# Expert loop written out, down weights issued by ScalarE, first token rows transposed earlier

### What is the reference?

```python
def swiglu(h, wg, wu, wd):
    return (jax.nn.silu(h @ wg) * (h @ wu)) @ wd
...
    top_idx, top_w = route(xt, w_router, router_bias)      # 8 of 64 experts a token
    routed = routed_experts(xt, top_idx, top_w.astype(xt.dtype), w_e_gate, w_e_up, w_e_down)
    shared = swiglu(xt, w_s_gate, w_s_up, w_s_down)
    return (routed + shared).reshape(B, S, D)
```

### What does the change do?

The loop of the experts is gone: all 64 are written out on every engine. The DMA of each down weight from expert 4 on moves from SyncE to ScalarE, between the two halves of the scaled result. The buffers for gathered rows are cleared one at a time, each ahead of its gather. The transposes of expert 0's rows stand ahead of the last shared down product, and wait for the ScalarE-emptied banks alone; VectorE does its part of them before the last shared addition. In expert 0, VectorE makes the slots of expert 4 between the two halves of the low weights.

```diff
-UNROLL = 20
-TURNS = 2
+ROWS_KEPT = 20
...
     def run_experts(eng, step):
-        turn[0] = 0
-        for e in range(AHEAD):
-            step(e, e, first=e == 0)
-        with eng.Fori(0, TURNS) as i:
-            turn[0] = i
-            for n in range(AHEAD, AHEAD + UNROLL):
-                step(i * UNROLL + n, n)
-        turn[0] = TURNS
-        for e in range(AHEAD + TURNS * UNROLL, E):
-            step(e, e - TURNS * UNROLL, last=e == E - 1)
+        for e in range(E):
+            step(e, e, first=e == 0, last=e == E - 1)
...
-        def load_next(e, n):
+        for e in range(E - GU_SLOTS):
             sp.wait_ge(gu_summed, e + 1)
-            load_gu(e + GU_SLOTS, gu_slot(n), gu_loaded[gu_slot(n)])
-            sp.wait_ge(down_summed, (e + 1) * 2)
-            load_d(e + SLOTS, (n + 2) % SLOTS, d_loaded[(n + 2) % SLOTS])
+            load_gu(e + GU_SLOTS, gu_slot(e), gu_loaded[gu_slot(e)])
...
         for e in range(AHEAD):
-            if e == 2:
-                for i in (2, 3):
-                    pool.memset(xg[i][:, :], 0.0).then_inc(xg_clear, 1)
-                pool.wait_ge(xg_clear, 4)
+            if e:
+                pool.memset(xg[e][:, :], 0.0).then_inc(xg_clear, 1)
+            pool.wait_ge(xg_clear, e + 1)
             gather_e(e, e)
...
             for j in range(2):
                 act.wait_ge(down_summed, e * 2 + (1 + j))
+                if j == 1 and e + SLOTS < E:
+                    s = (n + 2) % SLOTS
+                    act.dma_start(Wd[s], w_rows(a["w_e_down"][0][e + SLOTS])).then_inc(d_loaded[s], 16)
                 act.activation(y[n % 2][0:CAP, j * 512:(j + 1) * 512], bank[5 + j][0:CAP, :], ACT.Copy,
...
         shared_add(2)
-        shared_add(3)
...
             if not last:
                 gu_rest(e + 1, n + 1, 0)
+                if first:
+                    make_slots(e + AHEAD, n + AHEAD)
                 gu_rest(e + 1, n + 1, 1)
...
         transpose_x(0, 0)
+        shared_add(3)
         run_experts(dve, expert)
...
         shared_down(2)
-        shared_down(3)
-        pe.wait_ge(s_emptied, len(FILLS_S))
-        pe.wait_ge(v_emptied, len(FILLS_V))
...
             pe.wait_ge(h_made, e + 1)
-            if not first:
+            if first:
+                pe.wait_ge(v_emptied, len(FILLS_V))
+            else:
                 pe.wait_ge(hT_lo_made, e)
...
+        pe.wait_ge(s_emptied, len(FILLS_S))
         tokens_e(0, 0)
+        shared_down(3)
         run_experts(pe, expert)
```

More of the change, by code:

```diff
@@ L238, in build @@
     y_last_lo = at("y_last_lo", 172, D, dt=F32R)
-    idx_u = at("idx_u", 181.75, UNROLL, dt=U32)
-    w_slot = at("w_slot", 182, UNROLL)
+    idx_u = at("idx_u", 181.75, ROWS_KEPT, dt=U32)
+    w_slot = at("w_slot", 182, ROWS_KEPT)
     tab = at("tab", 192.5, TB, E, COLS, dt=BF16)
@@ L404, in gu_slot, with gu_count @@
         return (2, 3, 0, 1, 4)[n % GU_SLOTS]
-    def gu_count(turn, n):
-        return turn * (UNROLL // GU_SLOTS * 32) + (n // GU_SLOTS + 1) * 32
+    def gu_count(e):
+        return (e // GU_SLOTS + 1) * 32
     def gu_hi(n, j):
@@ L439, in y_free @@
         return (e - (n % 2)) * 8
-    turn = [0]
     def run_experts(eng, step):
-        turn[0] = 0
-        for e in range(AHEAD):
-            step(e, e, first=e == 0)
-        with eng.Fori(0, TURNS) as i:
-            turn[0] = i
-            for n in range(AHEAD, AHEAD + UNROLL):
-                step(i * UNROLL + n, n)
-        turn[0] = TURNS
-        for e in range(AHEAD + TURNS * UNROLL, E):
-            step(e, e - TURNS * UNROLL, last=e == E - 1)
+        for e in range(E):
+            step(e, e, first=e == 0, last=e == E - 1)
     block = ctx.enter_context(nc.Block())
@@ L643, in _ @@
         pool.wait_ge(v_filled, NO_V["gu", TB - 1] + 1)
-        for i in range(2):
-            pool.memset(xg[i][:, :], 0.0).then_inc(xg_clear, 1)
-        pool.wait_ge(xg_clear, 2)
+        pool.memset(xg[0][:, :], 0.0).then_inc(xg_clear, 1)
         pool.wait_ge(x1_stored, 16 * TB)
@@ L670, in gather_e @@
                 pool.wait_ge(xgT_summed, e * 2 - 6)
-            gather(n % 4, n % UNROLL, gathered[n % 4])
+            gather(n % 4, n % ROWS_KEPT, gathered[n % 4])
         def scatter_e(e, n, first=False):
@@ L677, in scatter_e @@
                 pool.wait_ge(scattered[n % 2], y_free(e, n))
-            scatter(n % 2, n % UNROLL, scattered[n % 2])
+            scatter(n % 2, n % ROWS_KEPT, scattered[n % 2])
         pool.wait_ge(y_cleared, TB * 16)
         for e in range(AHEAD):
-            if e == 2:
-                for i in (2, 3):
-                    pool.memset(xg[i][:, :], 0.0).then_inc(xg_clear, 1)
-                pool.wait_ge(xg_clear, 4)
+            if e:
+                pool.memset(xg[e][:, :], 0.0).then_inc(xg_clear, 1)
+            pool.wait_ge(xg_clear, e + 1)
             gather_e(e, e)
@@ L946, in finish_y @@
                 act.wait_ge(down_summed, e * 2 + (1 + j))
+                if j == 1 and e + SLOTS < E:
+                    s = (n + 2) % SLOTS
+                    act.dma_start(Wd[s], w_rows(a["w_e_down"][0][e + SLOTS])).then_inc(d_loaded[s], 16)
                 act.activation(y[n % 2][0:CAP, j * 512:(j + 1) * 512], bank[5 + j][0:CAP, :], ACT.Copy,
-                               scale=slot_weight(n % UNROLL)).then_inc(y_made, 1)
+                               scale=slot_weight(n % ROWS_KEPT)).then_inc(y_made, 1)
         def transpose_x(e, n):
@@ L955, in round_gu @@
         def round_gu(e, n):
-            act.wait_ge(gu_loaded[gu_slot(n)], gu_count(turn[0], n))
+            act.wait_ge(gu_loaded[gu_slot(n)], gu_count(e))
             if isinstance(e, int) and e < 3:
@@ L996, in _ @@
             act.wait_ge(down_summed, 2 * E - 1 + j)
-            act.activation(y_last_hi[0:CAP, cols], bank[5 + j][0:CAP, :], ACT.Copy, scale=slot_weight((E - 1) % UNROLL)).then_inc(last_his, 1)
+            act.activation(y_last_hi[0:CAP, cols], bank[5 + j][0:CAP, :], ACT.Copy, scale=slot_weight((E - 1) % ROWS_KEPT)).then_inc(last_his, 1)
         act.wait_ge(over["shift"], 1)
@@ L1423, in make_indices @@
             dve.wait_ge(idx_summed, e - (AHEAD - 1))
-            indices(n % UNROLL, idx_made)
+            indices(n % ROWS_KEPT, idx_made)
         def expert(e, n, first=False, last=False):
@@ L1431, in expert @@
             if last:
-                dve.tensor_copy(idx_f[0:CAP, :], idx_u[0:CAP, n % UNROLL:n % UNROLL + 1]).then_inc(picks_made, 1)
+                dve.tensor_copy(idx_f[0:CAP, :], idx_u[0:CAP, n % ROWS_KEPT:n % ROWS_KEPT + 1]).then_inc(picks_made, 1)
                 dve.wait_ge(tables, 8)
@@ L1446, in expert @@
                 transpose_x(e + 1, n + 1)
-            if not tail:
+            if not first and not tail:
                 make_slots(e + AHEAD, n + AHEAD)
@@ L1465, in _ @@
             dve.wait_ge(last_his, j + 1)
-            dve.scalar_tensor_tensor(y_last_lo[0:CAP, cols], bank[5 + j][0:CAP, :], slot_weight((E - 1) % UNROLL),
+            dve.scalar_tensor_tensor(y_last_lo[0:CAP, cols], bank[5 + j][0:CAP, :], slot_weight((E - 1) % ROWS_KEPT),
                                      y_last_hi[0:CAP, cols], ALU.mult, ALU.subtract).then_inc(last_los, 1)
```

### What did one profiled run look like?

The page is one execution under the profiler, slowest core; times in us unless marked ns, Lnnn a source line. Parts: engine busy times, 40 slices in busy tenths (PEclk is TensorE's granted clock), DMA queues, the critical chain, the costliest instruction groups (busy, mean ns, idle before and its releaser), DMA issues.

```text
span 985.7 us, 13198 instructions
## 1 busy us (share of the span) xinstructions
PE 924.8 (94%) x4354; PEld 677.6 (69%) x4354; DVE 802.4 (81%) x1257; ACT 656.9 (67%) x854; POOL 324.4 (33%) x190
## 2 busy tenths in 40 slices
PE   6999989889999999999999799999999999999991
PEld 2666865558655677777777577777777777777760
DVE  0459977657855899899989689999989999999868
ACT  2355255732214788888888588888878888888852
POOL 1217442000004243434344234434343434344320
PEclk9999999989999999999999899999999999999996
DMA  9431003431495799999999989999999999999954
GB/s 349 187 109 63 0 1 140 161 139 44 187 359 204 259 360 367 368 371 361 366 361 362 363 298 357 366 362 372 363 362 363 360 364 372 356 364 371 315 169 173
DMA packets 52456, 275.23 MB, mean 279 GB/s; under 512 B 10434, under 2 KB 11202, under 8 KB 26528
## 3 DMA queue, kind: packets, MB, share of 16 engines
q1 hardware_dynamic: 35280, 234.96, 61.5%
q0 software_dynamic: 15360, 37.50, 15.2%
q10 hardware_dynamic: 1744, 1.86, 0.6%
HBM read 257.77 MB, written 33.18 MB: 295 GB/s over the span
## 4 chain that ended last, share of the span: by engine, by line
PE 79%; DVE 11%; DMA 5%; issue 2%; ACT 2%; SPq 0%; ACTq 0%; POOLq 0%; DVEq 0%
PE bank L1529 71%; PE bank L1534 8%; DMA W<-in_w_e_up 3%; DVE sel L1139 2%; DVE top L1133 2%; DVE lg L1183 1%; DVE w_lo L1395 1%; DMA y_rows<-y,idx_u 1%; DMA rel<-in_rel_bias 1%; DVE lg L1180 1%; DVE sh_acc L1504 0%; ACT lg L837 0%; DVE yr L1509 0%; ACT w_hi L922 0%; DMA yr<-y_rows 0%
## 5 line engine op out<-in xcount | busy, mean ns | idle before, releaser
L1395 DVE TENSOR_TENSOR w_lo<-W,w_hi 128x2048 fp32r<-128x2048 f32 x104 | 238.2, 2293 | 53.8 <-ACT w_hi L922 52.1
L922 ACT ACTIVATE w_hi<-W 128x2048 fp32r<-128x2048 f32 x104 | 199.0, 1915 | 49.1 <-PE bank L1529 39.1
L661 POOL DMA_INDIRECT y_rows<-y,idx_u x63 | 102.6, 1629 | 358.2 <-ACT y L947 351.7
L1529 PE MATMUL bank<-w_hi,xgT_hi 128*96 128x512 f32 x512 | 208.1, 407 | 8.1 <-issue 6.5
L1529 PE MATMUL bank<-w_hi,xgT_lo 128*96 128x512 f32 x512 | 204.4, 399 | 0.0
L655 POOL DMA_INDIRECT xg<-x_rows,idx_u x64 | 153.0, 2391 | 42.2 <-DVE idx_u L1346 22.1
L1529 PE MATMUL bank<-w_lo,xgT_hi 128*96 128x512 f32 x416 | 164.3, 395 | 0.0
L1452 DVE TENSOR_TENSOR w_lo<-W,w_hi 128x2048 fp32r<-128x2048 f32 x63 | 144.4, 2292 | 1.2 <-ACT w_hi L981 0.5
L981 ACT ACTIVATE w_hi<-W 128x2048 fp32r<-128x2048 f32 x63 | 120.4, 1912 | 0.0
L1529 PEld LDWEIGHTS bank<-w_hi,xgT_hi 128*96 128x96 f32 x512 | 84.3, 165 | 41.8 <-issue 7.0
L1529 PEld LDWEIGHTS bank<-w_hi,xgT_lo 128*96 128x96 f32 x512 | 83.4, 163 | 36.7 <-issue 0.3
(11 more groups left out here) (241 smaller groups left out, 1479.5 us busy)
## 6 DMA issues: line engine op xcount, KB each, us to landing
W<-in_w_e_down SPq DMA_DIRECT2D x64, 1024.0 KB, 13.5
W<-in_w_e_gate SPq DMA_DIRECT2D x52, 1024.0 KB, 12.3
W<-in_w_e_up SPq DMA_DIRECT2D x52, 1024.0 KB, 18.3
fifth<-in_w_e_gate SPq DMA_DIRECT2D x12, 1024.0 KB, 12.5
fifth<-in_w_e_up SPq DMA_DIRECT2D x12, 1024.0 KB, 18.3
w_chan<-in_w_chan SPq DMA_DIRECT2D x4, 1024.0 KB, 26.5
w_out_sb<-in_w_out SPq DMA_DIRECT2D x2, 2048.0 KB, 9.0
yr<-y_rows SPq DMA_DIRECT2D x8, 512.0 KB, 5.3
```

The lines of the kernel that those rows point to most:

```text
L661: pool.indirect_dma_start(out=y_dram[buf][:, :], out_offset=bass.IndirectOffsetOnAxis(ap=idx_u[0:CAP, ibuf:ibuf + 1], axis=0), in_=y[buf][ ...
L922: act.activation(gu_hi(n, j), half(Wgu[gu_slot(n)], j), ACT.Copy).then_inc(gu_his, 1)
L1395: dve.tensor_tensor(half(Wgu_lo[s], j), half(Wgu[s], j), gu_hi(n, j), ALU.subtract).then_inc(gu_los, 1)
L1529: return pe.matmul(dst, lhsT, rhs, start=start, stop=stop)
```

### What were the times without the change?

| what | value |
|---|---|
| device time, median of 3 | 988.13 us (984.51 to 992.05) |
| the profiled execution | 987.51 us, its span 985.7 us |
| TensorE busy (PE) | 924.8 us, 94% |
| VectorE busy (DVE) | 802.4 us, 81% |
| ScalarE busy (ACT) | 656.9 us, 67% |
| DMA, 400 to 500 us (in the loop) | share 1.02, 366 GB/s |
| DMA, 300 to 320 us (shared expert to expert 0) | share 0.59, 207 GB/s |
| ScalarE in 400 to 500 us | 83.34 us busy |
| ScalarE waiting for an up weight's DMA, 880 to 960 us | 2.9 us in 3 waits |
| issue of one down weight's DMA on SyncE, median | 333 ns |

### What happened to the run time?

New time over old: 0.9922, so faster.

The changed kernel takes 981.45 us (median of 9 runs, 978.22 to 984.77), the kernel before 988.67 us (median of 9, 984.51 to 992.05): a ratio of 0.9922, 95% interval 0.9905 to 0.9939, so 0.8% faster. The forecast was 975 us in a range of 966 to 984.

What follows compares the result with a forecast made beforehand. TensorE was taken to bound the experts, with the DMA engines already full and setting the pace once the lead is used up: 988 - 19.7 - 1 + 9 - 1 = 975 us, range 966 to 984.

Steps and rivals of the forecast that it cites:

- The DMA engines are already full, and part of the gain comes back: Experts written out: DMA needs 10.0 us an expert where TensorE takes 9.63, so 30 x 0.3 = 9 us come back.
- The lead of the loads pays for the gap: Up weights' loads: their lead lets TensorE run at 9.63 us for about the first 30 experts, then DMA's pace holds.
- The turn of the loop costs 6.49 us of issue, the loop 0.33 us an expert: Loop of 40 experts: writing them out removes 13.2 us and the turn, 19.7 us, all on the path.
- The earlier transposes remove at most 1 or 2 us: Start of the experts: little gain, since the gathered rows have hardly landed by then; counted as 1 us.
- A queue of its own moves the same bytes; it may bring 1 us: Down weights' loads: overlap of three queues may raise the DMA rate a little; counted as 1 us.
- the forecast's way to no gain: Experts: three queues leave gate and up too small a share, every expert keeps 9.96 us, only the turn is saved; 984 us.
- ScalarE's issue: Issuing down weights costs ScalarE some 0.33 us of the 1.7 us it has free in each expert, off the path.

### Why was the prediction right or wrong?

**The main cause of the outcome.** Written out, the experts are held from expert 18 on by the DMA and no longer by TensorE, so that freeing TensorE shortened them by 0.7 us only. They are taken here from the transposes behind expert 1's gate and up product to expert 63's gate and up product, in one profiled execution of each kernel. TensorE alone needs 591.3 to 591.4 us for them: so long they took both times that the DMA was relieved, once by loading half of each down weight across all partitions (959.8 us in all) and once by scattering the results without adding (957.44 us). With the full traffic they take 615.0 us. The difference of 23.6 us is what the late loads cost. Of it the profile names 16.0 us as idle time of TensorE; 1.5 us more are expert 54's 24 matmuls, which took 7.12 us in place of 5.57 behind such a wait, at a granted clock of 0.66 from 850 to 855 us; the rest is not broken down. The loop before cost TensorE about as much: 40 experts at 10.00 - 9.635 us, which is 14.6 us, and 8.9 us at its turn, 23.5 us together. Taking out the loop uncovered the DMA's pace, and 615.7 us became 615.0.

What was gained is what the DMA gained. One part is the start: with the earlier transposes put in alone, loop and single queue kept, the kernel took 985.46 us where the kernel before took 990.14 (ratio 0.9948, 0.9926 to 0.9970). The other is the hole that the loop's turn tears into the loads, since loads are issued only as TensorE frees slots: beside the early transposes, writing out brought 5.2 us with one queue (985.46 to 980.26). With two it was 4.5 us by the medians (985.92 in the loop, 981.45 written out, on another chip), but there the intervals against the kernel before overlap (0.9913 to 0.9961, 0.9905 to 0.9939). In the kernel before, the DMA at the turn carried

```profile
540.00:550.00 10.00, 10.00 (x53) 7.73 (x52) 9.07 (x11) 8.37 (x10) 4.18 (x2) 1.00 1.03 370
...
560.00:570.00 10.00, 9.49 (x36) 6.84 (x37) 4.83 (x5) 5.16 (x6) 0.98 (x1) 0.73 0.85 306
570.00:580.00 10.00, 10.00 (x52) 7.71 (x51) 9.05 (x12) 8.31 (x10) 4.21 (x2) 1.00 0.79 281
```

306 and 281 GB/s (last column, us and engines before it) in two stretches of 10 us, in place of some 365: 1.4 MB too little, 3.9 us of DMA time, which, as an estimate, is most of what writing out was worth, in place of the 23.5 us by which TensorE was relieved.

**"The DMA engines are already full, and part of the gain comes back."** Right, and it is what kept the time in the range. The step that was sized wrong is how much comes back: 9 us were forecast, 23.6 us measured. Both factors of it were off, and so was their product: with the lead gone after 30 experts, 34 are left, and 10.0 - 9.63 is 0.37 us, so its own figures give 12.6 us and not 30 x 0.3 = 9. The prediction let TensorE keep 9.63 us for about the first 30 experts; the chain leaves TensorE at expert 18, at 488.91 us. And it took 10.0 us as the DMA's pace, from 3.65 MB at 365 GB/s; the experts that hung on loads took 10.20 us each. That rate is the mean over 16 DMA engines, but a weight is ready only when its last share has landed. In the landing records of the trace, gate and up of expert 54 come in 32 shares: 16 of them had landed 4.3 us after the first, and the last 30.4 us after it. With the scatter's addition left out the same 32 came within 17.1 us, with half of each down weight left out within 4.2 us. This fits a pace slower than the mean rate gives; that it is the cause, and why some shares come so late, was not shown.

**"The lead of the loads pays for the gap."** Right as a mechanism, and misread as a budget. The kernel before had spent its lead by the end too: the up weight of its expert 62 was issued at 898.38 us and landed at 928.97, 30.6 us later, where the up weights issued up to 375 us needed 8 to 16 us (medians of three stretches). A lead that the old schedule has spent by its end can't pay for a faster one. The sum should have started from the landings: from expert 5's to expert 62's last share it took 600.4 us before and 596.2 us after.

**"The turn of the loop costs 6.49 us of issue, the loop 0.33 us an expert."** Right that both would go; they were taken too small. Around the turn the chain of the kernel before shows

```profile
550.56 3.08 PE bank L1529 x16
...
560.51 8.04 PE bank L1529 x24
...
569.41 3.10 PE bank L1529 x16
```

From the expert ahead of the turn to the one behind it that is 569.41 - 550.56 = 18.85 us, 8.9 us above the loop's pace: 6.49 us of issue, and 24 matmuls that took 8.04 us in place of 5.66 behind it, at a granted clock of 0.73 from 560 to 570 us. The loop's pace over 19 experts was 10.00 us, not the 9.96 us of the two that I had picked. TensorE was relieved of 23.5 us, not 19.7 us. This error and that of what comes back have opposite signs.

**"The earlier transposes remove at most 1 or 2 us."** Too low: 5 us, by the run with that part alone (3 to 7 by its interval). The gathered rows had landed, and TensorE transposed them right behind the third shared product. Before, expert 0's product began at 312.37 us, 3.1 us after the last shared one had ended: 0.83 us of issue, the transposes, 0.50 us of ScalarE and 1.03 us of VectorE. After, it began at 308.10, and ScalarE's rounding for expert 1, which the prediction had left out, moved from 316.99 to 309.48 us:

```profile
304.33 0.86 PE bank L1513 x8
305.19 3.48 PE bank L1508 x8
...
309.48 1.93 ACT w_hi L896
...
317.70 7.37 PE bank L1508 x24
```

From 308.69 to 317.66 us the chain after runs over VectorE and ScalarE; before, it did so from 316.99 to 322.97 us. Of the 5.6 us by which the transposes of expert 1 come earlier, 1.5 us were already there when the third shared down product began, at 300.63 us in place of 302.12. In the seven kernels with the earlier transposes this start lies between 297.28 and 302.93 us, so these 1.5 us are no more than two executions differ by. From it to the transposes of expert 1 all seven take 24.4 to 24.5 us and the kernel before 28.6: the move itself is worth 4.1 us.

**"A queue of its own moves the same bytes; it may bring 1 us."** No effect that can be measured, in either setting: with the experts written out and one queue the kernel took 980.26 us (ratio 0.9899, 0.9873 to 0.9925), with two queues 981.45 (0.9922, 0.9905 to 0.9939); with the loop and two queues 985.92 us (0.9937, 0.9913 to 0.9961), with one 985.46 (0.9948). What it does is shift which loads are late: with the experts written out, down weights land in 24.7 us and up weights in 30.7 us with one queue, in 11.0 and 35.3 us with two (medians of the whole execution), while ScalarE waits for up weights for 32.6 and 32.1 us. So the forecast's way to no gain, in which three queues take gate and up's share and the time is 984 us, came near the time but not by its cause. ScalarE's issue took 0.3 us each, off the chain, as forecast. The Trainium skill, "DMA: Bandwidth & Descriptors", section "Queues, rings and completion order", says that each DMA engine serves in turn the queues that have work for it; by that rule, which the trace agrees with (11.0 and 35.3 us), the small queue gets its loads early and the large one bears the backlog.

**The chances.** 0.62 stood on faster by over 1%; it was 0.8%, and fell within 1%, which had 0.35. The sum of 975 us was 6.5 us low: 14.6 us too little given back, against 3.8 us too little for the loop and some 4 us too little for the start, and 1 us for the queue that did not come; this leaves about 1 us, less than the measurement is uncertain. That 975 us came as near as it did is luck in part, as the errors had opposite signs.

### What carries over to other kernels?

When two limits lie within a few per cent of each other, the gain of lifting one is the distance to the other, and the way to measure it is a run in which the other is relieved: here 591 us of TensorE against 615 us of DMA. A load latency that grows through a stage is a lead being spent; look at what is left of it at the end of the old schedule before counting on it. And make the DMA cheaper, not only earlier: another queue for the same bytes brought nothing here, while leaving out the addition of the scatter, or a sixth of the weights, brought 22 to 24 us.

### What did the runs show of the hardware that I had not expected?

- A load into 64 of the 128 partitions cost the DMA engines 4.38 us for each MB, a load of the same size into all 128 cost 2.53 us. With such loads beside them, the 172 MB of SyncE's queue took 500 us of all 16 engines in place of 454.
- Scattering rows with addition took 0.6 us more of all 16 DMA engines for each scatter than writing them over, under the same loads of weights, and without it the engines carried 380 GB/s in place of about 366, at the same share of 1.02.
- The turn of a loop of 20 experts stopped TensorE for 6.5 to 6.9 us and then cost another 2.4 to 2.7 us, as 24 matmuls took 8.04 to 8.37 us in place of 5.66: in the 10 us around the pause the granted clock was 0.55 and 0.56 in the two kernels with early transposes and loop, and 0.73 in the 10 us behind it in the kernel before.
- In the loop the same matmuls ran at 10.00 us an expert, written out at 9.635 us, with no wait in between that the profile names. What slows them there stays open.
- The shares of a load can land far apart when the engines are full: up to 31.8 us between the first and the last of the 32 shares of one expert's gate and up, and up to 8.8 us between the 16 of one down weight.
